# Turning the prefix rows with transfers: 28 of 32 chunk transposes moved from TensorE and ScalarE to SyncE's queue

## The chip, the cores and the metric

The kernel runs as one program on all 8 cores of one Trainium2 chip. Each core works on 4096 tokens (32 chunks of 128) of a batch of 4 sequences of 8192 tokens; no core waits for another. The metric is the device time of the slowest core, in microseconds. Three runs of the kernel before gave 2010.17, 2005.88 and 2065.18, median 2010.17. The execution that the profile comes from took 2002.74, and the span between the first and the last instruction of its slowest core (core 7) is 2001.2.

## What is computed

A decoder block on a residual stream of width 1024. The part that the change touches is retention, a linear recurrence with one state per head that runs through the whole sequence:

```
h = RMSNorm(x);  k_r, v_r = h @ W_in[:, keys], h @ W_in[:, values]      # 4 heads, 128 and 256 wide
kv_n    = (k_r * decay * dk**-0.5).T @ v_r        # per chunk n of 128 tokens
state_n = exp(log_gamma*128) * state_(n-1) + kv_n # per head, 128 x 256
o_n     = inner(q, k, v) + (q * decay) @ state_(n-1)
```

After it come a sliding-window attention with sinks, gates, an output projection, two further RMSNorms and a squared-ReLU MLP of width 4096.

## The kernel before, in words

Two cores share a sequence. The second one needs the retention state at its first token, so every core first runs a **prefix** over the 32 chunks ahead of its own (zeros for a first half). Then come four more stages: `first` (projections, retention, window attention, chunk by chunk), `second` (mixers' output), `up` and `down` (the MLP). Each engine has its own program, written out by hand; semaphores tie them together. The order on an engine is the order in the code.

The prefix doesn't form the values. It uses the product's associativity: the state is (k.T @ h) @ W_v, so the prefix sums k.T against the raw rows, `nt` (1024 x 512), and multiplies by the value weights once at the end. Per chunk `i`:

* GpSimd loads rows in pairs of chunks `p = i // 2` (`load(p)`, L522 to L528): 1 MB of float32 is read and cast to bf16 on the way into `xb`, a ring of 8 pairs. GpSimd's transfers go through the software queue, q0. Behind some of the pairs stand eight weight transfers each (`weights`, L530, and L554).
* TensorE turns the 128 x 1024 rows by eight identity products into a PSUM bank (`tr(i)`, L387 to L394), ScalarE copies the bank to `pxT[i % 2]` (L443), and TensorE multiplies by the key weights (`keys(i)`, L396 to L405, 8 matmuls of 512 columns).
* ScalarE sums the squares of the rows (L436), VectorE makes three small operations of it (L462 to L467) and scales the keys into `pkd` (L473).
* `outer(gi, ft)` (L407 to L415) multiplies the rows of four chunks (group `gi`) by their `pkd`, for one of eight slices `ft` of the width; two of them stand behind each `keys(i)` from i = 4 on, and VectorE adds each into `nt` (L481, L484). The last group's eight stand at the end.
* On every third chunk VectorE centres a block of the value weights (`centre(k)`, L487 to L500; k = 0 to 7 at i = 5, 8, ..., 26). SyncE loads these blocks (`wvf`, 512 KB each, L587) on its own hardware queue, q1.

`load(p)` for p of 8 and more waits for `outer` of the group that read the ring's slot (`pe_pn`), so a pair is asked for some nine chunks ahead of its use.

Of the kernel before, what the change touches and what calls it, by code (L numbers as in the profile page):

```python
# [7 lines left out]
BF16 = mybir.dt.bfloat16  # L8
# [6 lines left out]
NX = 32  # L15
# [2 lines left out]
QR, KR, VR, GR, QS, KS, VS = 0, 512, 1024, 2048, 3072, 3584, 3712  # L18
NSF, NSM = 13, 9
NU = 52  # L20


def _consts(first_half):
# [61 lines left out]
def build():  # L85
# [40 lines left out]
    bankh = [b[:].bitcast(BF16) for b in bank]  # L126

    sb = Sb(nc)
# [47 lines left out]
    xs = sb.ring(2, [128, D], BF16, "xs")  # L176
    bias = sb([128, 8, 256], BF16, "bias")
    sg = sb.ring(2, [128, 1024], F32, "sg")
    Sbf = sb.ring(2, [128, 1024], BF16, "Sbf")
    qrT = sb.ring(2, [128, 4, 128], BF16, "qrT")  # L180
    krT = sb.ring(2, [128, 4, 128], BF16, "krT")
# [25 lines left out]
    pss = sb.ring(4, [128, 8], F32, "pss")  # L207
    vm = sb.ring(2, [128, 4], F32, "vm")
    pxT = sb.ring(2, [128, 8, 128], BF16, "pxT")
    assert sb.off <= top  # L210


# [161 lines left out]
                 (7, 2, 3, ALU.add))  # L374
    DOWN_COPIES = ((2, 0), (5, 3))

    def part_at(s):
        return 64 * (s // 2 + 1) if s < 16 else 512 + 16 * ((s - 16) // 2 + 1)

# [4 lines left out]
    def pe_prefix(pe):  # L384
        pe.wait_ge(ld_ident, 16)

        def tr(i):  # L387
            pe.wait_ge(ld_xp[i // 2 % 8], 16 * (i // 16 + 1))
            if i >= 2:
                pe.wait_ge(ac_pxT, i - 1)  # L390
            for k in range(8):
                ins = pe.transpose(out=bankh[i % 2][:, k * 128:(k + 1) * 128],
                                   in_=xb[i // 2 % 8][:, i % 2, k * 128:(k + 1) * 128], identity=ident[:])
            ins.then_inc(pe_ptr, 1)  # L394

        def keys(i):  # L396
            pe.wait_ge(ac_pxT, i + 1)
            if i == 0:
                pe.wait_ge(ve_wk, 8)
            if i >= 2:  # L400
                pe.wait_ge(ve_pkd, i - 1)
            for k in range(8):
                ins = pe.matmul(bank[2 + i % 2][:], lhsT=pxT[i % 2][:, k, :], rhs=wk[:, k, :],  # L403
                                start=(k == 0), stop=(k == 7))
            ins.then_inc(pe_pk, 1)  # L405

        def outer(gi, ft):  # L407
            n = 8 * gi + ft
            pe.wait_ge(ve_pkd, min(4 * gi + 4, NX))
            if n >= 4:  # L410
                pe.wait_ge(ve_pn, n - 3)
            for i in range(4 * gi, min(4 * gi + 4, NX)):
                ins = pe.matmul(bank[4 + n % 4][:], lhsT=xb[i // 2 % 8][:, i % 2, ft * 128:(ft + 1) * 128],  # L413
                                rhs=pkd[i % 8][:], start=(i == 4 * gi), stop=(i == min(4 * gi + 3, NX - 1)))
            ins.then_inc(pe_pn, 1)  # L415

        tr(0)
        tr(1)
        for i in range(NX):
            keys(i)  # L420
            if i + 2 < NX:
                tr(i + 2)
            if i >= 4:
                outer(i // 4 - 1, 2 * (i % 4))
                outer(i // 4 - 1, 2 * (i % 4) + 1)
        for ft in range(8):
            outer(NGX - 1, ft)

    def act_prefix(act):
        for i in range(NX):  # L430
            act.wait_ge(ld_xp[i // 2 % 8], 16 * (i // 16 + 1))
            if i >= 1:
                act.wait_ge(ac_pss, i)
            if i >= 4:
                act.wait_ge(ve_prd, i - 3)
            act.activation(out=junk[:], in_=xb[i // 2 % 8][:, i % 2, :], func=AF.Square,  # L436
                           accum_out=pss[i % 4][:, 0:1]).then_inc(ac_pss, 1)
            act.wait_ge(pe_ptr, i + 1)
            if i >= 2:
                act.wait_ge(pe_pk, i - 1)  # L440
            if i == 20 or i == 24:
                act_squares(act, -1 if i == 20 else 0)
            act.copy(out=pxT[i % 2][:], in_=bankh[i % 2][:, 0:1024].rearrange("p (k t) -> p k t", k=8)  # L443
                     ).then_inc(ac_pxT, 1)
        for ft in range(8):
            act.wait_ge(ve_pn, 8 * (NGX - 1) + ft + 1)
            act.activation(out=ntb[:, ft, :], in_=nt[:, ft, :], func=AF.Copy, scale=gT[:, ft:ft + 1]).then_inc(ac_nb, 1)
# [68 lines left out]
    def pool_prefix(pool):  # L516
        pool.memset(epst[:], EPS).then_inc(po_init, 1)
        pool.memset(nhalf[:], -0.5).then_inc(po_init, 1)
        for i in range(3):
            pool.memset(vs[i][:], 1.0).then_inc(po_init, 1)  # L520

        def load(p):  # L522
            if p >= 8:
                pool.wait_ge(pe_pn, 8 * ((p - 8) // 2 + 1))
                pool.wait_ge(pe_ptr, min(2 * (p - 8) + 2, NX))
                pool.wait_ge(ac_pss, min(2 * (p - 8) + 2, NX))
            pool.dma_start(out=xb[p % 8][:], in_=xp_d[p * 256:p * 256 + 256, :].rearrange("(c p) d -> p c d", p=128)
                           ).then_inc(ld_xp[p % 8], 16)  # L528

        def weights(w, c0, c1):  # L530
            for k in range(8):
                pool.dma_start(out=winA[:, k, c0:c1], in_=w_in_d[k * 128:(k + 1) * 128, c0:c1]).then_inc(w, 16)

        load(0)
        pool.wait_ge(ld_wkf[0], 64)
        load(1)
        pool.wait_ge(ld_wkf[1], 64)
        load(2)
        load(3)
        for k in range(8):  # L540
            pool.tensor_copy(out=winA[:, k, KR:KR + 512], in_=wkf[:, k, :]).then_inc(po_kr, 1)
        pool.wait_ge(ld_sk, 16)
        pool.tensor_scalar(out=nsink[:], in0=nsink[:], scalar1=-1.0, scalar2=None, op0=ALU.mult).then_inc(po_init, 1)
        for p in range(4, 16):
            pool.wait_ge(pe_ptr, 2 * (p - 4) + 1)
            load(p)
            if p == 5:
                weights(ld_ksvs, KS, KS + 256)
            if p == 8:
                weights(ld_qr, QR, QR + 512)  # L550
            if p == 10:

                for k in range(8):
                    pool.dma_start(out=winA[:, k, QS:QS + 512], in_=w_qs_d[k * 128:(k + 1) * 128, :]).then_inc(ld_qs, 16)  # L554
            if p == 12:
                weights(ld_gr, GR, GR + 512)
            if p == 14:
                weights(ld_gr, GR + 512, GR + 1024)
        pool_root(pool, -1)
        pool_root(pool, 0)  # L560

    def sp_prefix(sp):
        sp.dma_start(out=ident[:], in_=c_id_d[:, :]).then_inc(ld_ident, 16)
        sp.dma_start(out=gT[:], in_=gT_d[:, :]).then_inc(ld_gT, 16)
        sp.dma_start(out=c_pd[:], in_=c_pd_d[:, :]).then_inc(ld_gT, 16)
        for k in range(8):
            sp.dma_start(out=wkf[:, k, :], in_=w_in_d[k * 128:(k + 1) * 128, KR:KR + 512]).then_inc(ld_wkf[k // 4], 16)
        sp.dma_start(out=nsink[:], in_=sinks_d[0:1, :].partition_broadcast(128)).then_inc(ld_sk, 16)

        sp.wait_ge(ve_wk, 8)  # L570
        sp.wait_ge(po_kr, 8)
        for k in range(8):
            if k >= 2:
                sp.wait_ge(ve_wv, k - 1)
            if k == 2:
                for t_, d_ in ((c_dt, c_dt_d), (c_ge, c_ge_d)):
                    sp.dma_start(out=t_[:], in_=d_[:, :]).then_inc(ld_c1, 16)
                sp.dma_start(out=ktab[:], in_=c_kt_d[0:1, :].partition_broadcast(128)).then_inc(ld_c1, 16)
            if k == 3:
                sp.dma_start(out=bias[:], in_=c_bias0_d[:, :].rearrange("p (h k) -> p h k", h=8)).then_inc(ld_c1, 16)  # L580
            if k == 4:
                sp.dma_start(out=gpre[:], in_=g_pre_d[0:1, :].partition_broadcast(128)).then_inc(ld_c1, 16)
            if k == 5:
                load_rows(sp, -1)
            if k == 6:
                load_rows(sp, 0)
            sp.dma_start(out=wvf[k % 2][:], in_=w_in_d[k * 128:(k + 1) * 128, VR:VR + 1024]).then_inc(ld_wv[k % 2], 16)  # L587

    def pe_first(pe):
# [13 lines left out]
        def qr(c):  # L605
            pe.wait_ge(ld_xT[c % 3], xT_at(c))
            if c == 0:
                pe.wait_ge(ld_qr, 128)
                pe.wait_ge(ac_pxT, NX)
            else:  # L610
                pe.wait_ge(ac_v, 2 * c - 1)
            for t in range(4):
                ins = feat(c, QR, 0, t, lambda k: winA[:, k, QR + t * 128:QR + (t + 1) * 128])
            ins.then_inc(pe_qr, 1)
# [935 lines left out]
    def pe_up(pe):  # L1550
# [15 lines left out]
        for n in range(NQ):  # L1566
# [1 line left out]
            a = 3 * (n % 2)  # L1568
            x, y = hb[g % 2], hT[g % 2]
            if g == 0:  # L1570
                pe.wait_ge(ld_wt[q], 16)
            if q == 0:
                pe.wait_ge(ld_hT[g % 2], 16 * (g // 2 + 1))
                pe.wait_ge(ve_hb, 5 * (g + 1))
# [314 lines left out]
    def pe_down(pe):  # L1889

        def product(g, p, b, first, lhs):
            if g == 0:
                pe.wait_ge(ld_wt[p], 48)
            for k in range(16):
                ins = pe.matmul(bank[b][:], lhsT=lhs(k // 2, k % 2), rhs=wv[p][k // 8][:, k % 8, :], start=(first and k == 0),  # L1895
                                stop=(k == 15), skip_group_check=not first)
# [268 lines left out]
```

## Time and profile before

| | us |
|---|---|
| median of three runs | 2010.17 |
| the profiled execution, its time | 2002.74 |
| its slowest core, first to last instruction | 2001.2 |
| the prefix on that core, to the end of the last `outer` | 146.3 |
| TensorE busy over the span | 1940.2 (97%) |

The page divides the span into 40 slices of 50 us; the prefix takes the first three. TensorE's busy share, DMA's busy share and the granted clock can be read for any stretch. The DMA share is the time that all packets took, divided by 16 engines and the stretch; as packets can overlap, it can be over 1. Bytes are those written, so a transfer that casts from float32 to bf16 reads twice what is shown. In the rows a mean of a matmul's time counts its way through the array; the distance between two starts is what it costs when they follow one another.

### The profile page before, as it was taken

Reading aid. Unit: us, or ns where it says so; the run is one execution under the profiler, and the core shown is the slowest. Engines: PE = TensorE matmul, PEld = TensorE weight load, DVE = VectorE, ACT = ScalarE, POOL = GpSimd, SP = SyncE. Lnnn points to the kernel's source line nnn. Section 1 sums busy time; section 2 is a strip of 40 time slices with the busy share of each in tenths; the row PEclk is TensorE's granted clock in tenths of the full one; section 3 lists DMA queues with packets and bytes.
Section 4 is the critical chain, followed back from the end, with each engine's and each line's share of the span. In section 5 each row is a group of like instructions: output and inputs, shape, how many; then the busy total and the mean of one; then the engine's idle time right before and its main releaser. Section 6 shows DMA issues by size and latency. Waiting matters only on the chain.

```text
span 2001.2 us, 49713 instructions; the slowest of 8 cores (1991.5 to 2001.2 us)
## 1 busy us (share of the span) xinstructions
PE 1940.2 (97%) x16428; PEld 1366.1 (68%) x16428; DVE 1182.2 (59%) x2283; ACT 838.6 (42%) x1820; POOL 786.3 (39%) x1008
## 2 busy tenths in 40 slices
PE   6998999999999999999999999999999999999997
PEld 3556667677777787787877878888888744444443
DVE  4875777777777634444443455666665555555553
ACT  4544555555555423233232336666666511111111
POOL 3403544444442245455522223666663222222221
PEclk9999999999999999999999999999999999999999
DMA  9959898988878996988446547566666874444441
GB/s 173 203 101 164 198 207 196 206 200 199 189 190 157 168 244 171 249 210 205 143 139 170 115 159 242 169 185 185 188 187 197 276 276 169 170 178 169 169 178 64
DMA packets 343578, 368.00 MB, mean 184 GB/s; under 512 B 214816, under 2 KB 269216, under 8 KB 338464
## 3 DMA queue, kind: packets, MB, share of 16 engines
q1 hardware_dynamic: 323712, 324.96, 59.2%
q0 software_dynamic: 15296, 22.55, 8.0%
q10 hardware_dynamic: 4320, 17.30, 2.6%
q8 instruction: 138, 2.26, 0.5%
q14 instruction: 112, 0.92, 0.2%
HBM read 210.87 MB, written 125.83 MB: 168 GB/s over the span
## 4 chain that ended last, share of the span: by engine, by line
PE 81%; DMA 6%; DVE 4%; issue 4%; ACT 3%; SPq 1%; POOL 0%; DVEq 0%; ACTq 0%; POOLq 0%
PE bank L1895 19%; PE bank L1556 12%; PE bank L1217 11%; PE bank L601 10%; PE bank L1210 8%; PE bank L595 7%; PE bank L1272 5%; DMA PTs<-P 2%; PE bank L403 2%; PE bank L413 2%; DMA xb<-xprev 1%; DMA u_s<-uo 1%; DVE uf L1715 1%; ACT P L824 1%; PE bank L720 1%
## 5 line engine op out<-in xcount | busy, mean ns | idle before, releaser
L1556 PE MATMUL bank<-hb,wu 128*128 128x256 bf16 x2560 | 303.7, 272 | 10.7 <-DVE hb L1680 4.6
L1895 PE MATMUL bank<-wv,uc 128*128 128x512 bf16 x1280 | 281.5, 379 | 0.3 <-issue 0.3
L1556 PEld LDWEIGHTS bank<-hb,wu 128*128 128x128 bf16 x2560 | 246.5, 98 | 49.1 <-issue 18.9
L601 PE MATMUL bank<-winA,xT 128*128 128x512 bf16 (+1 forms) x1288 | 247.7, 347 | 1.3 <-issue 1.3
L1217 PE MATMUL bank<-xTg,wg 128*128 128x256 bf16 x2048 | 235.3, 273 | 0.0
L1895 PEld LDWEIGHTS bank<-wv,uc 128*128 128x128 bf16 x1280 | 125.2, 98 | 151.5 <-issue 0.7
L1217 PEld LDWEIGHTS bank<-xTg,wg 128*128 128x128 bf16 x2048 | 200.6, 98 | 27.2
L595 PE MATMUL bank<-xT,winA 128*128 128x128 bf16 x3336 | 202.4, 219 | 1.7 <-DMA xT<-xs 1.7
L595 PEld LDWEIGHTS bank<-xT,winA 128*128 128x128 bf16 x3336 | 189.2, 98 | 9.1 <-issue 1.8
L601 PEld LDWEIGHTS bank<-winA,xT 128*128 128x128 bf16 x1288 | 114.0, 98 | 109.2 <-issue 3.0
L1419 POOL TENSOR_TENSOR mT<-t,t 128x512 bf16<-128x512 f32 x64 | 81.2, 1269 | 193.9 <-DVE t L1378 193.9
L1556 PE MATMUL bank<-hT,wu 128*128 128x256 bf16 x1024 | 132.7, 272 | 1.3 <-ACT ud L1618 1.0
L2037 POOL TENSOR_TENSOR dss<-dss 128x1 f32<-128x1 f32 x32 | 13.5, 423 | 292.6 <-ACT junk L1940 292.6
L824 ACT ACTIVATE P<-bank,nm 128x256 bf16<-128x256 f32 x256 | 105.5, 471 | 47.4 <-DVE nm L918 44.7
L1769 POOL TENSOR_TENSOR uo<-u 128x512 bf16<-128x512 f32 x64 | 68.5, 1070 | 142.8 <-ACT u L1622 142.8
L1210 PE MATMUL bank<-retTg,wro 128*128 128x256 bf16 x1024 | 122.2, 272 | 0.1
L1895 PE MATMUL bank<-wv,uT 128*128 128x512 bf16 x512 | 115.7, 379 | 0.0
L1272 PE MATMUL bank<-wo,mT 128*128 128x512 bf16 x512 | 113.3, 379 | 1.1 <-POOL mT L1419 1.1
L1707 DVE TENSOR_TENSOR ud<-ud,bank 128x512 f32<-128x512 f32 x64 | 44.0, 687 | 115.4 <-ACT ud L1618 95.1
L1375 DVE TENSOR_TENSOR t<-bank,sgr 128x512 f32<-128x512 f32 x64 | 44.2, 691 | 112.6 <-PE bank L1210 112.3
L918 DVE CUSTOM_DVE_ANT_0 bank<-bank,bias,nsink 128x256 f32<-128x256 f32 x256 | 108.7, 487 | 1.6 <-PE bank L691 1.5
L1556 PEld LDWEIGHTS bank<-hT,wu 128*128 128x128 bf16 x1024 | 99.3, 98 | 15.1 <-issue 3.8
(139 smaller groups left out, 3272.1 us busy)
## 6 DMA issues: line engine op xcount, KB each, us to landing
uT<-u_s SPq DMA_DIRECT2D x16, 2048.0 KB, 8.9
u_s<-uo SPq DMA_DIRECT2D x104, 256.0 KB, 3.4
xin<-x SPq DMA_DIRECT2D x32, 512.0 KB, 5.6
xres<-x SPq DMA_DIRECT2D x32, 512.0 KB, 5.6
out<-xres SPq DMA_DIRECT2D x32, 512.0 KB, 3.7
cx<-out SPq DMA_DIRECT2D x16, 1024.0 KB, 4.9
out<-cx SPq DMA_DIRECT2D x32, 512.0 KB, 2.9
wv<-wv_s SPq DMA_DIRECT2D x14, 1024.0 KB, 9.6
```

Of the source, the lines that this page charges most:

```text
L595: ins = pe.matmul(bank[b][:, t * 128:(t + 1) * 128], lhsT=lhs(k), rhs=xT[c % 3][:, k, :], start=(k == 0), stop=(k == 7))
L601: ins = pe.matmul(bank[b][:, off:off + n], lhsT=xT[c % 3][:, k, :], rhs=winA[:, k, c0:c0 + n], start=(k == 0), stop=(k == 7))
L824: ins = act.activation(out=P[:, half, g * 2 + r, :], in_=bank[(6 if half == 0 else 4) + g][:, r * 256:(r + 1) * 256], func=AF.Exp, scale=- ...
L918: dve.tensor_tensor_reduce(out=s, in0=s, in1=bias[:, h, :], scale=1.0, scalar=nsink[:, h:h + 1], op0=ALU.add, op1=ALU.min, accum_out=nm[c ...
L1210: ins = pe.matmul(bank[b][:, t * 256:(t + 1) * 256], lhsT=w[:, k, c0 + t * 128:c0 + (t + 1) * 128], rhs=src[:, k, :], start=(k == 0), stop ...
L1217: ins = pe.matmul(bank[b][:, t * 256:(t + 1) * 256].rearrange("p (c t) -> p c t", c=2), lhsT=wg[:, k, c0 + t * 128:c0 + (t + 1) * 128], rh ...
L1272: ins = pe.matmul(bank[4 + 2 * cc + ct][:], lhsT=mT[g % 2][:, dt, cc * 128:(cc + 1) * 128], rhs=wo[:, dt, ct * 512:(ct + 1) * 512], start= ...
L1375: dve.tensor_tensor(out=t1[n % 2][:], in0=bank[2][:], in1=sgr[n % 2][:], op=ALU.mult).then_inc(ve_t1, 1)
L1419: pool.tensor_tensor(out=mT[g % 2][:, 2 * j:2 * j + 2, :].rearrange("p k t -> p (k t)"), in0=t1[n % 2][:], in1=t2[n % 2][:], op=ALU.add).t ...
L1556: ins = pe.matmul(bank[b][:, t * 256:(t + 1) * 256], lhsT=wu[q][:, p - 1, k, t * 128:(t + 1) * 128], rhs=rhs(k), start=(first and t == 0 a ...
L1769: pool.tensor_tensor(out=uo[n % 3][:, k, k, :], in0=src[n % 2][:], in1=src[n % 2][:], op=ALU.mult).then_inc(po_q, 1)
L1895: ins = pe.matmul(bank[b][:], lhsT=lhs(k // 2, k % 2), rhs=wv[p][k // 8][:, k % 8, :], start=(first and k == 0), stop=(k == 15), skip_grou ...
```

## The change

`pxT` becomes a ring of four. Chunks 0 to 3 (`TD = 4`) are turned as before. For chunks 4 to 31 the function `turn(i)` on SyncE issues one transfer that transposes 128 x 1024 bf16 from `xb` to `pxT[i % 4]`; it waits for the rows and, for the ring, for `keys(i-4)`. `keys(i)` waits for that transfer (`ld_wt`, whose later uses in the MLP stages are offset by `px_all`). ScalarE keeps only the squares. GpSimd's loads of pairs 4 and up wait for the squares (`ac_pss`) in place of the transposes (`pe_ptr`). The `wvf` loads are interleaved: `values(k)` stands behind `turn(3k+2)`.

```diff
+TD = 4
-            pe.wait_ge(ac_pxT, i + 1)
+            if i < TD:
+                pe.wait_ge(ac_pxT, i + 1)
+            else:
+                pe.wait_ge(ld_wt[i % 4], px_at(i))
...
-                ins = pe.matmul(bank[2 + i % 2][:], lhsT=pxT[i % 2][:, k, :], rhs=wk[:, k, :],
+                ins = pe.matmul(bank[2 + i % 2][:], lhsT=pxT[i % 4][:, k, :], rhs=wk[:, k, :],
...
-            if i + 2 < NX:
+            if i + 2 < TD:
                 tr(i + 2)
...
+            if i >= TD:
+                continue
+            act.wait_ge(pe_ptr, i + 1)
...
-            pool.wait_ge(pe_ptr, 2 * (p - 4) + 1)
+            pool.wait_ge(ac_pss, 2 * (p - 4) + 1)
...
+        def turn(i):
+            sp.wait_ge(ld_xp[i // 2 % 8], 16 * (i // 16 + 1))
+            if i >= 4:
+                sp.wait_ge(pe_pk, i - 3)
+            sp.dma_start_transpose(out=pxT[i % 4][:], in_=xb[i // 2 % 8][:, i % 2, :]).then_inc(ld_wt[i % 4], 16)
...
+        for i in range(2, NX):
+            if i >= TD:
+                turn(i)
+            k = (i - 2) // 3
+            if i % 3 == 2 and k < 8:
+                values(k)
```

The order on **SyncE**, from the first `wvf` load on. Before:

```order
L587 DMA wvf_145<-w_in 128x1024 [waits ve_wk,po_kr]
L587 DMA wvf_146<-w_in 128x1024
L577 DMA c_dt_74<-c_dt 128x512 [waits ve_wv]
L577 DMA c_ge_59<-c_ge 128x4
L578 DMA ktab_88<-c_kt 128x512
L587 DMA wvf_145<-w_in 128x1024
L580 DMA bias_102<-c_bias 128x2048 [waits ve_wv]
L587 DMA wvf_146<-w_in 128x1024
```

And now:

```order
L604 DMA wvf_145<-w_in 128x1024 [waits ve_wk,po_kr]
L587 DMA_TRANSPOSE pxT_155<-xb_128 128x8x128 [waits ld_xp2,pe_pk]
L587 DMA_TRANSPOSE pxT_156<-xb_128 128x8x128 [waits ld_xp2,pe_pk]
L604 DMA wvf_146<-w_in 128x1024
L587 DMA_TRANSPOSE pxT_157<-xb_129 128x8x128 [waits ld_xp3,pe_pk]
L587 DMA_TRANSPOSE pxT_158<-xb_129 128x8x128 [waits ld_xp3,pe_pk]
L587 DMA_TRANSPOSE pxT_155<-xb_130 128x8x128 [waits ld_xp4,pe_pk]
L594 DMA c_dt_74<-c_dt 128x512 [waits ve_wv]
L594 DMA c_ge_59<-c_ge 128x4
L595 DMA ktab_88<-c_kt 128x512
L604 DMA wvf_145<-w_in 128x1024
```

The 28 transposing transfers stand in one queue with the eight weight blocks, one block behind every third of them.

The order on **TensorE** for one chunk in the middle of the prefix. Before:

```order
L403 MATMUL bank<-wk_134,pxT_156 128x512 [waits ac_pxT,ve_pkd]
L403 MATMUL bank<-wk_134,pxT_156 128x512 x7
L392 MATMUL bank<-ident_43,xb_130 128x128 [waits ld_xp4,ac_pxT]
L392 MATMUL bank<-ident_43,xb_130 128x128 x7
L413 MATMUL bank<-pkd_135,xb_126 128x512 [waits ve_pkd,ve_pn]
L413 MATMUL bank<-pkd_136,xb_126 128x512
L413 MATMUL bank<-pkd_137,xb_127 128x512
L413 MATMUL bank<-pkd_138,xb_127 128x512
```

And now:

```order
L414 MATMUL bank<-wk_134,pxT_157 128x512 [waits ld_wt2,ve_pkd]
L414 MATMUL bank<-wk_134,pxT_157 128x512 x7
L424 MATMUL bank<-pkd_135,xb_126 128x512 [waits ve_pkd,ve_pn]
L424 MATMUL bank<-pkd_136,xb_126 128x512
L424 MATMUL bank<-pkd_137,xb_127 128x512
L424 MATMUL bank<-pkd_138,xb_127 128x512
```

Eight transposes per chunk are gone, and the wait in front of the keys is for a transfer now.

## Rows read from the trace of the kernel before

**Rows 1.** The page: span, and busy time of each engine.

```profile
span 2001.2 us, 49713 instructions; the slowest of 8 cores (1991.5 to 2001.2 us)
PE 1940.2 (97%) x16428; PEld 1366.1 (68%) x16428; DVE 1182.2 (59%) x2283; ACT 838.6 (42%) x1820; POOL 786.3 (39%) x1008
```

**Rows 2.** Stretches: length, busy PE, PEld, DVE, ACT, POOL; granted clock, DMA share, GB/s.

```profile
20.00:40.00 20.00, 20.00 (x129) 10.71 (x128) 10.78 (x28) 13.26 (x21) 10.51 (x19) 1.00 1.07 183
40.00:60.00 20.00, 20.00 (x124) 10.31 (x123) 16.71 (x38) 10.80 (x16) 5.69 (x10) 1.00 1.06 182
60.00:80.00 20.00, 20.00 (x124) 10.29 (x123) 16.71 (x37) 10.80 (x17) 8.47 (x15) 1.00 1.08 197
80.00:100.00 20.00, 20.00 (x124) 10.24 (x122) 16.93 (x34) 11.94 (x18) 9.87 (x18) 1.00 1.09 215
100.00:120.00 20.00, 19.42 (x120) 9.89 (x119) 16.08 (x37) 11.08 (x18) 1.10 (x3) 1.00 1.06 166
120.00:140.00 20.00, 19.54 (x109) 9.49 (x108) 17.36 (x37) 5.91 (x9) 0.00 (x0) 1.00 0.18 34
```

**Rows 3.** Timeline: one chunk on TensorE, and a wait for a row load.

```profile
41.29 1.89 PE L403 MATMUL bank<-wk,pxT 128*128 128x512 bf16 x8
43.02 0.61 PE L392 MATMUL bank<-ident,xb 128*128 128x128 bf16 x8
43.47 1.89 PE L413 MATMUL bank<-pkd,xb 128*128 128x512 bf16 x8
45.19 1.89 PE L403 MATMUL bank<-wk,pxT 128*128 128x512 bf16 x8
110.07 0.61 PE L392 MATMUL bank<-ident,xb 128*128 128x128 bf16 x8 [0.58 <-DMA xb<-xprev]
```

**Rows 4.** Timeline, VectorE over three chunks, one of them with a centring.

```profile
76.17 0.15 DVE L462 TENSOR_SCALAR pss<-pss 128x1 f32<-128x1 f32 x1
78.97 0.14 DVE L462 TENSOR_SCALAR pss<-pss 128x1 f32<-128x1 f32 x1
81.76 0.14 DVE L462 TENSOR_SCALAR pss<-pss 128x1 f32<-128x1 f32 x1
83.67 0.69 DVE L484 TENSOR_TENSOR nt<-bank,nt 128x512 f32<-128x512 f32 x1 [0.22 <-PE bank L413]
84.53 0.69 DVE L484 TENSOR_TENSOR nt<-bank,nt 128x512 f32<-128x512 f32 x1 [0.17 <-DVE nt L484]
87.87 0.15 DVE L462 TENSOR_SCALAR pss<-pss 128x1 f32<-128x1 f32 x1
```

**Rows 5.** DMA from 130 to 137 us: one transposing transfer of 128x1024 alone.

```profile
DMA packets 1056, 0.26 MB, mean 37 GB/s; under 512 B 1056, under 2 KB 1056, under 8 KB 1056
q1 hardware_dynamic: 1056, 0.26, 19.3%
xT<-xs SPq DMA_TRANSPOSE x1, 3.1
```

**Rows 6.** DMA by queue, 20 to 60 and 60 to 100 us: packets, MB, share.

```profile
q0 software_dynamic: 3541, 4.63, 77.7%
q1 hardware_dynamic: 998, 2.62, 28.3%
xb<-xprev POOLq DMA_DIRECT2D x6, 512.0 KB, 15.7
...
q0 software_dynamic: 3680, 4.49, 75.8%
q1 hardware_dynamic: 1018, 3.68, 32.3%
xb<-xprev POOLq DMA_DIRECT2D x6, 512.0 KB, 23.2
wvf<-w_in SPq DMA_DIRECT2D x4, 512.0 KB, 11.4
```

**Rows 7.** The chain of waits around the end of the prefix: start, us, what.

```profile
82.16 27.67 DMA xb<-xprev
136.14 1.27 DVE xs L879
139.26 7.07 PE bank L413 x32
146.33 0.45 PE bank L595 x8
```

**Rows 8.** DMA by queue in three stretches of 2 us: 22, 26 and 92.

```profile
q0 software_dynamic: 177, 0.33, 101.9%
...
q1 hardware_dynamic: 98, 0.39, 77.3%
q0 software_dynamic: 43, 0.06, 26.7%
...
q1 hardware_dynamic: 86, 0.35, 58.6%
q0 software_dynamic: 104, 0.14, 45.3%
```

**Rows 9.** Timeline: last chunk's keys; the first keys, after TensorE's wait.

```profile
135.19 1.89 PE L403 MATMUL bank<-wk,pxT 128*128 128x512 bf16 x8
18.88 3.57 PE L403 MATMUL bank<-wk,pxT 128*128 128x512 bf16 x8 [6.46 <-DVE wk L454]
```

**Rows 10.** Stretches of 2 us in stage `first`, columns as in Rows 2.

```profile
178.00:180.00 2.00, 0.65 (x17) 0.59 (x18) 1.03 (x3) 0.00 (x0) 2.00 (x3) 1.00 1.05 79
180.00:182.00 2.00, 1.79 (x6) 0.68 (x7) 1.79 (x8) 0.00 (x0) 1.76 (x4) 0.51 0.95 86
```

More of the change, by code:

```diff
@@ L178, in build @@
     sg = sb.ring(2, [128, 1024], F32, "sg")
+    sbf_at = sb.off
     Sbf = sb.ring(2, [128, 1024], BF16, "Sbf")
@@ L209, in build @@
     pxT = sb.ring(2, [128, 8, 128], BF16, "pxT")
+    pxT += [sb.at(sbf_at + 2048 * i, [128, 8, 128], BF16, "pxT") for i in range(2)]
     assert sb.off <= top
@@ L375, in build, with px_at @@
     DOWN_COPIES = ((2, 0), (5, 3))
+    def px_at(i):
+        return 16 * len(range(TD + (i - TD) % 4, i + 1, 4))
+    px_all = [px_at(NX - 4 + (i - NX) % 4) for i in range(4)] + [0] * 4
     def part_at(s):
@@ L437, in act_prefix @@
                            accum_out=pss[i % 4][:, 0:1]).then_inc(ac_pss, 1)
-            act.wait_ge(pe_ptr, i + 1)
-            if i >= 2:
-                act.wait_ge(pe_pk, i - 1)
             if i == 20 or i == 24:
                 act_squares(act, -1 if i == 20 else 0)
-            act.copy(out=pxT[i % 2][:], in_=bankh[i % 2][:, 0:1024].rearrange("p (k t) -> p k t", k=8)
+            if i >= TD:
+                continue
+            act.wait_ge(pe_ptr, i + 1)
+            if i >= 4:
+                act.wait_ge(pe_pk, i - 3)
+            act.copy(out=pxT[i % 4][:], in_=bankh[i % 2][:, 0:1024].rearrange("p (k t) -> p k t", k=8)
                      ).then_inc(ac_pxT, 1)
@@ L524, in load @@
                 pool.wait_ge(pe_pn, 8 * ((p - 8) // 2 + 1))
-                pool.wait_ge(pe_ptr, min(2 * (p - 8) + 2, NX))
+                pool.wait_ge(pe_ptr, min(2 * (p - 8) + 2, TD))
                 pool.wait_ge(ac_pss, min(2 * (p - 8) + 2, NX))
@@ L568, in sp_prefix, with values @@
         sp.dma_start(out=nsink[:], in_=sinks_d[0:1, :].partition_broadcast(128)).then_inc(ld_sk, 16)
-        sp.wait_ge(ve_wk, 8)
-        sp.wait_ge(po_kr, 8)
-        for k in range(8):
+        def turn(i):
+            sp.wait_ge(ld_xp[i // 2 % 8], 16 * (i // 16 + 1))
+            if i >= 4:
+                sp.wait_ge(pe_pk, i - 3)
+            sp.dma_start_transpose(out=pxT[i % 4][:], in_=xb[i // 2 % 8][:, i % 2, :]).then_inc(ld_wt[i % 4], 16)
+        def values(k):
             if k >= 2:
@@ L587, in sp_prefix @@
             sp.dma_start(out=wvf[k % 2][:], in_=w_in_d[k * 128:(k + 1) * 128, VR:VR + 1024]).then_inc(ld_wv[k % 2], 16)
+        sp.wait_ge(ve_wk, 8)
+        sp.wait_ge(po_kr, 8)
+        for i in range(2, NX):
[4 more added lines that the diff above has]
+                values(k)
     def pe_first(pe):
@@ L608, in qr @@
                 pe.wait_ge(ld_qr, 128)
-                pe.wait_ge(ac_pxT, NX)
+                pe.wait_ge(ac_pxT, TD)
             else:
@@ L1570, in pe_up @@
             if g == 0:
-                pe.wait_ge(ld_wt[q], 16)
+                pe.wait_ge(ld_wt[q], px_all[q] + 16)
             if q == 0:
@@ L1892, in product @@
             if g == 0:
-                pe.wait_ge(ld_wt[p], 48)
+                pe.wait_ge(ld_wt[p], px_all[p] + 48)
             for k in range(16):
```

## The prediction

> **What bounds the kernel now.** I read the page first: TensorE is busy for 97% of the span and no other engine for more than 59% [rows 1], so over the whole kernel time comes off TensorE's path or not at all. The change touches the prefix alone, 146.3 us on the profiled core, where the next stage's matmuls take over [rows 7], so I then read that stage by stretches. From 20 to 100 us TensorE is busy throughout, and VectorE is close behind with 16.7 of 20 us. But one more column stands at its limit: the DMA share is 1.06 to 1.09 until 120 us and then 0.18 [rows 2]. The 16 engines have packets all the time up to TensorE's chunk 26, and are nearly idle while it does the rest, because the ring lets row loads run about nine chunks ahead. Even so they are barely on time: one row load took 27.67 us to land and stands in the chain of waits [rows 7], and TensorE waited 0.58 us for it at 110 us [rows 3]. So two resources carry the prefix, TensorE with 3.9 us per chunk, and the transfers, which end 26 us before the stage does. The change takes work from the first and gives it to the second.
>
> **What TensorE gives back.** In one chunk the keys start at 41.29, the transposes at 43.02, the outer products at 43.47 and the next keys at 45.19 [rows 3]. The period is 3.90 us, of which the eight transposes take 0.45. Of 28 chunks that is 28 x 0.45 = 12.6 us, if nothing else becomes the bound. VectorE does: three chunks with one centring take 76.17 to 87.87 = 11.7 us there, and its waits for TensorE in them (such as 0.22, [rows 4]) sum to about 0.6 us, so alone it would need 11.1, or 3.70 per chunk. Centrings run through chunk 26. So chunks 4 to 27 gain at most 3.90 - 3.70 = 0.20 each (4.8 us), the last four 0.45 each (1.8 us): 6.6 us in all. ScalarE's copies (28) go too, which costs and brings nothing: with 10.8 to 13.3 of 20 us it isn't the bound [rows 2]. Loads that wait for the squares in place of the transposes start a little earlier; nothing, since the slots of pairs 8 and up wait for outer products anyway.
>
> **What the transfers cost.** One transfer of this very shape ran alone in the trace: 1056 packets, 19.3% of 7 us, so 1.35 us of all 16 engines, and 3.1 us from issue to landing [rows 5]. 28 of them are 37.8 us of the 16 engines. At the share that the stretch before sustains, 1.07 [rows 2], that is 35.3 us of time. With the same loads and no idle time, transfers that now end at 120 us end at 155.3. The last transpose lands about 3.1 - 1.35 = 1.8 us behind that, at 157. From the last chunk's keys to the end of the last outer product it takes 146.3 - 135.2 = 11.1 us [rows 7, 9]. The prefix ends at 168 in place of 146.3: **+22 us**. Put otherwise: the reserve is 146.3 - 11.1 - 1.8 - 120 = 13.4 us, the work added is 35.3. The gain on TensorE is lost in waits. This is the floor of the case in which transposes cost the engines what they cost alone.
>
> Here a rule speaks the other way. The Trainium skill (Advanced Engine Details and Errata, X-Bar Transpose) says transposing transfers are as fast as plain ones on this chip, at 350 to 400 GB/s. Rows 5 don't agree: 0.26 MB in 1.35 us is 195 GB/s. By the rule, at 375, the term would be an estimated 28 x 0.70 / 1.07 = 18 us, and the prefix would end about 5 us later than before.
>
> **What idle time adds.** The floor has the engines never idle. Two things break that. First, ring and order: SyncE issues `turn(i)` only when `keys(i-4)` is done, and each third transpose stands behind a 512 KB block in q1, which takes 11.4 us to land [rows 6]; three periods of 3.9 are 11.7. Second, q0 and q1 share the engines. If they alternate packet by packet while both have work, a transpose of 66 packets per engine lets 66 of q0's through, 177 of which filled 16 engines for 2 us [rows 8], or 0.18 us each. It would take some 66 x (0.02 + 0.12) = 9 us, 0.12 being the mean of q0's large and small packets: 0.777 x 40 us x 16 / 3541 = 0.14 each [rows 6], less the overlap. Row loads then run ahead until the ring is full, and later the transposes run alone with the engines half idle. For a group of four chunks (15.6 us now) q0 has 0.767 x 15.6 = 12 us of work. Within these 12 us, stretched by 1.3 transposes to 13 or 14, the other 2.7 chunks wait; they follow at VectorE's 3.7, 10 us. That is 23.7 in place of 15.6, +8.1 for each of six groups: **+49 us** as the ceiling. The contested stretches lie between: q1 got 98 packets to 43 of q0 at 26 us, and 86 to 104 at 92 us [rows 8]; but these were large packets, not a transpose's small ones. I take a third of the way from 22 to 49, since q1 held 57 to 77% of the time in both: +10 on top of the floor.
>
> **The sum.** 2002.7 (the profiled execution) + 22 + 10 = 2034.7. The later stages shift whole: their first work waits for the last outer products, as now, and the transposes for stage `first` stand behind `turn(31)` on SyncE, which is issued when `keys(27)` is done, so they aren't late. The median of the three runs is 7.4 us above the profiled execution, another run 3.1 above; between them lies 2037 to 2042, and I say **2037**.
>
> **Rivals.**
>
> *Forecast: the transfers take over as the bound*, +22 to +45 on 2002.7 and 3 to 4 more for the median: 2027 to 2052. Chance 0.50.
>
> *A, the transposes fit in, and it gets faster.* Place: the DMA engines from 20 to 120 us. A share of 1.07 may mean packets that wait for the memory, not engines that are full. For it: q0 wrote 0.33 MB in 2 us, so read 0.66, 330 GB/s [rows 8], and a transfer inside the core's own buffer would not queue for that memory. Against: packets of 0.18 us fill the engines' time with hardly any overlap. The Trainium skill has the mechanism (DMA: Bandwidth & Descriptors, Where 436 GB/s comes from): memory binds transfers from HBM at about 358 GB/s per core, transfers within SBUF go up to 435; no row here separates the two. It decides if a transpose costs the loads under 0.5 us: then 28 x 0.5 / 1.07 = 13 us fit into the reserve of 13.4. Time: -6.6, so 1996, or about 2000 as a median. Chance 0.20.
>
> *B, loads and transposes take turns*, the ceiling above: 2002.7 + 49 = 2052, as a median 2055. For it rows 8's 86 to 104, against it 98 to 43. Chance 0.22.
>
> *C, the clock goes too.* TensorE would be busy for 3.45 of some 5.1 us per chunk. After a wait the first eight key matmuls took 3.57 in place of 1.89 [rows 9], and behind a stretch of 0.65 busy in 2 us the granted clock was 0.51, the 1.2 GHz level [rows 10]. At that level a chunk's 16 matmuls take 2 x 3.45 = 6.9 us, more than the transfers need. If it held for the prefix: 28 x (6.9 - 3.9) = +84, so 2087. The other side: the clock was back after a few us there. Chance 0.05. (The Trainium skill, TensorE: Matmul & The Clock Gate, HAM oscillation, describes waits for data that drop the clock again and again; by that rule it is this case.)
>
> The last 0.03 is for what I haven't thought of.
>
> **How the numbers follow.** The runs tell about 2% from no change, 40 us, so 1970 and 2050. Faster by that much has no case: 0.01. Slower is B (0.22), C (0.05) and the upper end of the forecast (0.06): 0.33. The rest, 0.66, is within 2%. Below 2010 lies A with 0.20, so the range must reach it: **1996 to 2066**, which leaves out C and the far end of B. The forecast's own range is its 2027 to 2052.
>
> **What would show it.** TensorE's period in the prefix: 3.9 becomes 5 on average, with waits in front of the keys for `pxT<-xb`. The DMA share stays above 1 until about 155 us and the next stage starts at 170 to 180. The first transposes land in 5 to 10 us, those after the last row load in 3 to 4. Row loads p of 12 and up are issued 15 us later than now. In case A the period is 3.7, the share stays at 1.07 but bytes rise, and the stage ends at 140. In case B transposes land in 9 us and more while q0 has work, in alternation with stretches under 0.5 of DMA share. In case C the granted clock shows 0.5. I'd be wrong in the step that matters if the 1.35 us of a lone transfer isn't what it costs in a crowd.

## The result and the profile after

| us | before | after |
|---|---|---|
| median (4 runs each) | 2011.08 | 2061.59 |
| lowest | 2005.88 | 2055.41 |
| the profiled execution | 2002.74 | 2055.97 |
| end of the prefix, mean of the 8 cores | 146.4 | 198.3 |
| span, mean of the 8 cores | 1997.7 | 2050.1 |

The changed kernel takes 1.028 times as long, with an interval of 1.0252 to 1.0307: slower by more than 2%. Executions of the same kernel that were disturbed are left out of the ratio. The prefix became 51.9 us longer and the whole span 52.4, so the loss lies in the prefix, and the later stages only shift.

The head of the page after (core 3 was the slowest), to be held against [rows 1]:

```profile
span 2054.4 us, 49207 instructions; the slowest of 8 cores (2042.8 to 2054.4 us)
PE 1936.0 (94%) x16204; PEld 1352.6 (66%) x16204; DVE 1184.3 (58%) x2283; ACT 812.8 (40%) x1792; POOL 785.9 (38%) x1008
```

TensorE has 224 matmuls fewer, but its share of the span fell from 97% to 94%. The stretches of 20 us, columns as in [rows 2]:

```profile
20.00:40.00 20.00, 9.64 (x48) 4.33 (x48) 5.50 (x18) 9.86 (x16) 11.64 (x21) 0.84 1.09 171
40.00:60.00 20.00, 17.39 (x67) 7.12 (x68) 10.05 (x22) 2.50 (x5) 0.00 (x0) 0.82 0.88 161
60.00:80.00 20.00, 10.56 (x48) 4.33 (x47) 12.23 (x27) 5.54 (x10) 5.69 (x10) 1.00 1.17 205
80.00:100.00 20.00, 10.69 (x49) 4.43 (x48) 10.11 (x21) 3.45 (x6) 5.71 (x10) 0.96 1.15 165
100.00:120.00 20.00, 16.75 (x64) 6.63 (x64) 12.98 (x25) 4.58 (x8) 5.70 (x10) 0.87 1.19 185
120.00:140.00 20.00, 12.53 (x48) 4.88 (x48) 10.54 (x23) 4.59 (x8) 5.70 (x10) 0.91 1.24 188
140.00:160.00 20.00, 11.01 (x49) 4.61 (x50) 9.87 (x20) 3.45 (x6) 2.33 (x4) 1.00 1.25 176
160.00:180.00 20.00, 19.73 (x92) 8.83 (x91) 16.54 (x37) 4.60 (x8) 0.00 (x0) 1.00 0.51 78
```

Where TensorE and VectorE had 20 and 16.7 us of work in 20, they have, from 60 to 100 us, 10.6 and 10 to 12. Until 160 the DMA share is higher, up to 1.25, but for 0.88 from 40 to 60. Only then does the prefix run at full speed. What TensorE waited for, as us in total, times and the longest; and what the tile `pxT` says of its transfers: what one issue took of SyncE (least, median and most, in ns), and the us from issue to landing:

```profile
PE bank L414 <- DMA pxT<-xb: 51.4, 16, 11.7
```

```profile
L587 SPq DMA_TRANSPOSE pxT<-xb x28: 1215/2604/10057, 26.2 to 172.2; - x28
DMA to landing us min/median/max: 3.0/12.8/20.6
```

The transposes land 12.8 us after their issue as a median, 20.6 at worst, where the lone one of [rows 5] took 3.1. The other seven cores waited 41.7 to 51.5 us for `pxT`. In the chain of waits they stand where [rows 7] had one row load:

```profile
28.30 20.63 DMA pxT<-xb
69.45 10.00 SPq L587
...
85.42 14.22 DMA pxT<-xb
116.08 17.70 DMA pxT<-xb
142.90 16.69 DMA pxT<-xb
189.37 7.07 PE bank L424 x32
```

**Why a transpose takes so long** is in the counts of packets, by queue: packets, MB, share. Each pair of lines is one stretch of 2 us, at 42 (mostly row loads in q0), 70 (weights in q0) and 38 us (weights of half the width); the last two lines are the stretches at 50 and 158, with q0 empty or nearly so:

```profile
q0 software_dynamic: 205, 0.36, 95.6%
q1 hardware_dynamic: 203, 0.05, 19.4%
...
q0 software_dynamic: 308, 0.29, 94.9%
q1 hardware_dynamic: 312, 0.07, 33.9%
...
q0 software_dynamic: 501, 0.23, 87.0%
q1 hardware_dynamic: 502, 0.12, 50.6%
...
q1 hardware_dynamic: 1742, 0.43, 108.2%
...
q1 hardware_dynamic: 2032, 0.50, 115.0%
```

While both queues have work, they get the same number of packets, whatever the size of a packet. A row load writes 2 KB packets, and the mean packet of q0 took 0.15 us there (0.956 x 2 us x 16 / 205); those of a transpose have 248 B on the mean. So beside row loads a transpose gets 203 of its 1056 packets in 2 us and needs 10.4 us; beside weights, whose packets are smaller, 312 and 6.8 us; alone 1742 and 1.2 us. The Trainium skill (DMA: Bandwidth & Descriptors, Issuing engines are not separate DMA queues) says that transfers of SyncE and GpSimd run on the same 16 engines and interleave; the trace agrees, with 205 to 203 as the measure of it.

What it does to the stage can be read on TensorE: start, us, and in brackets the idle time before.

```profile
41.36 3.57 PE L414 MATMUL bank<-wk,pxT 128*128 128x512 bf16 x8 [11.71 <-DMA pxT<-xb]
44.72 3.19 PE L424 MATMUL bank<-pkd,xb 128*128 128x512 bf16 x8
...
72.73 1.89 PE L414 MATMUL bank<-wk,pxT 128*128 128x512 bf16 x8 [3.06 <-DMA pxT<-xb]
...
79.81 1.89 PE L414 MATMUL bank<-wk,pxT 128*128 128x512 bf16 x8 [3.46 <-DMA pxT<-xb]
...
86.79 1.89 PE L414 MATMUL bank<-wk,pxT 128*128 128x512 bf16 x8 [3.37 <-DMA pxT<-xb]
...
163.28 1.89 PE L414 MATMUL bank<-wk,pxT 128*128 128x512 bf16 x8
165.01 1.89 PE L424 MATMUL bank<-pkd,xb 128*128 128x512 bf16 x8
166.74 1.89 PE L414 MATMUL bank<-wk,pxT 128*128 128x512 bf16 x8
```

Beside weights, two chunks follow at 7.1 us (72.73, 79.81), the time of one transpose there; with q0 empty at 3.46 (163.28, 166.74), TensorE's own pace.

Not every wait on this core is turn-taking. The next chunk came at 86.79, after 7.0 us again, but q0 was nearly empty by then: from 82 to 84 it moved 6 packets, and q1 only 184, at a share of 102.8%, so 0.18 us each (1.028 x 2 us x 16 / 184), where a transpose's take 0.02 alone. From 136 to 146 something like it happened. The three waits behind these stretches (3.37, 3.16 and 3.60 us) are 10.1 of the 51.4. What slows the packets there is open.

GpSimd asks for row loads 8, 10, 12 and 14 here:

```profile
60.36 0.71 POOL L540 DMA_DIRECT2D xb<-xprev  x1 [27.58 <-PE bank L424]
...
84.11 0.73 POOL L540 DMA_DIRECT2D xb<-xprev  x1 [18.05 <-PE bank L424]
...
112.14 0.73 POOL L540 DMA_DIRECT2D xb<-xprev  x1 [22.32 <-ACT junk L447]
...
134.29 0.73 POOL L540 DMA_DIRECT2D xb<-xprev  x1 [16.45 <-PE bank L424]
```

A group of four chunks takes (134.29 - 60.36) / 3 = 24.6 us; before it took 15.6. It is a cycle: row loads and weights arrive, transposes crawl and TensorE starves; q0 runs dry, the transposes left mostly finish at once, TensorE catches up and frees slots of the ring, and the next loads start. From 54 to 56 us no DMA engine moved a packet, and the share of 40 to 60 is 0.88.

The account of core 3: 16 waits of 51.4 us, less 28 x 0.45 = 12.6 for the transposes that are gone, plus 7.4 us of longer matmuls behind waits (3.57 and 3.19 above where others take 1.89, and the like at 99.96 and 128.31), plus 1.1 us of later start and 0.5 more of other waits: 47.8 of the 50.1 us between the 146.3 of [rows 7] and the 196.4 at which its prefix ends. The other 2.3 I can't assign.

### The profile page after: what moved, and what is told of

Its sections match the earlier page's. It is cut to its first block, busy times and chain, and to the rows that moved or that the text cites. A ratio compares the mean times of both kernels' runs of the same rounds, so it can differ in the third digit from the quotient of the medians.

```text
span 2054.4 us, 49207 instructions; the slowest of 8 cores (2042.8 to 2054.4 us)
## 1 busy us (share of the span) xinstructions
PE 1936.0 (94%) x16204; PEld 1352.6 (66%) x16204; DVE 1184.3 (58%) x2283; ACT 812.8 (40%) x1792; POOL 785.9 (38%) x1008
## 4 chain that ended last, share of the span: by engine, by line
PE 73%; DMA 9%; DVE 5%; issue 4%; ACT 3%; SPq 3%; POOL 1%; ACTq 0%; DVEq 0%; POOLq 0%
PE bank L1921 18%; PE bank L1243 11%; PE bank L627 10%; PE bank L1236 8%; PE bank L621 7%; PE bank L1582 7%; PE bank L1298 5%; DMA pxT<-xb 3%; DMA u_s<-uo 2%; DMA PTs<-P 2%; PE bank L424 1%; DVE uf L1741 1%; SPq L587 1%; DMA uin<-w_down 1%; PE bank L414 1%
## 5 line engine op out<-in xcount | busy, mean ns | idle before, releaser
L414 PE MATMUL bank<-wk,pxT 128*128 128x512 bf16 x256 | 66.1, 405 | 57.9 <-DMA pxT<-xb 51.4
```

The costliest lines, as they stand in the source:

```text
L414: ins = pe.matmul(bank[2 + i % 2][:], lhsT=pxT[i % 4][:, k, :], rhs=wk[:, k, :], start=(k == 0), stop=(k == 7))
```

## The experiments

The theory from here on (T, **turn-taking**): while both queues have work, the engines serve them packet by packet in turn; what a transpose costs is the time of 66 packets of the other queue. Its rival (E, **engine time**) is the prediction's floor: a transpose costs the 16 engines 1.35 us wherever it runs, and the sum of all packets sets the pace. Others were the depth of the ring, the value blocks ahead of transposes in q1, and the clock. Unless said otherwise a diff is against the changed kernel. The kernel before, on the same chip, took 2004.44 beside the runs on row loads, on weights, the first with spare transposes and `TD = 18`; 2003.79 beside the second one with spare transposes, the ring of eight, the value blocks and `TD = 28`; 2007.98 beside the other four. But for `TD = 28` and the last version, a time is that of one execution. "Prefix" is its mean end over the cores (146.4 before, 198.3 after).

### Taking q0's work away

The row loads of pairs 8 to 15 left out:

```diff
         def load(p):
             ...
+            if p >= 8:
+                return
             pool.dma_start(out=xb[p % 8][:], in_=xp_d...
```

> Changed kernel, with the row loads of pairs 8 to 15 left out (chunks 16 to 31 work on the rows that lie in the ring), so from about 60 us on the software queue holds only the weights. Turn-taking theory: a transposing transfer is slow only while the software queue has packets, since the engines take one packet of each queue in turn. Chunks 16 to 31 then run at 3.7 us but for short stretches with weights, and the prefix ends at 150 to 160 us in place of 196. Theory of the queue itself (a transfer of this kind from this ring, behind value blocks, is slow whatever else runs): 28 transfers still take 5 to 6 us each and the prefix ends at 185 or later. Clock theory (TensorE's lower clock holds the prefix back): the same as the first, as the waits go.

2025.17, prefix 169.9: 28 us of the 52 came back. That is 10 us later than T's range of 150 to 160: the weights alone still starve the transposes.

```profile
PE bank L414 <- DMA pxT<-xb: 26.5, 6, 10.7
```

Six waits are left, at 39.6, 47.2, 65.5, 74.2, 97.5 and 130.7: during the first pairs, and behind each issue of weights (58.4, 83.6, 103.4, 117.2).

The other half: the rows as in the change, but all 40 weight transfers behind the last row load:

```diff
-            if p == 5:
-                weights(ld_ksvs, KS, KS + 256)
-            if p == 8:
-                weights(ld_qr, QR, QR + 512)
...
+        weights(ld_ksvs, KS, KS + 256)
+        weights(ld_qr, QR, QR + 512)
...
         pool_root(pool, -1)
```

> Changed kernel, with all 40 weight transfers of the software queue issued behind the last row load. The row loads alone are 4096 of its 9216 packets. Turn-taking: the number of software packets between two transposes falls, each with its turn; at most half the packets remain, so half of the 51 us of waits, 20 to 25 us, goes from the rows' stretch; the weights then stand in the way of the last transposes or of the next stage, giving back up to 40 us x 0.3. Prefix end 170 to 185. Theory that the bytes count (the engines are simply full): the same bytes before the end, prefix end unchanged at 190 to 200.

2042.31, prefix 188.9, with 42.5 us of waits in 11. Only 9 of 52 us came back. That misses T's range of 170 to 185, and is close to the 190 to 200 of full engines, so this run doesn't speak for T. q0 had the same packets to move before the end: moving its work isn't taking it away.

Both together: no row loads after pair 7, and weights only behind `keys(27)`, so that q0 is empty for most of the prefix:

```diff
+            if p >= 8:
+                return
...
+        pool.wait_ge(pe_pk, 28)
+        weights(ld_ksvs, KS, KS + 256)
```

> Changed kernel with the software queue all but empty: no row loads for pairs 8 to 15 (stale rows are used) and all weight transfers behind the last keys but four. Turn-taking: after the first eight pairs no transpose meets a row packet; the 10 to 15 us of waits before 50 us remain, then VectorE's 3.7 us per chunk; prefix end 155 to 160. If transposes were slow by themselves or behind the value blocks, waits would go on after 60 us and the end would be 170 or later.

2029.86, prefix 172.7, which needs care. It misses T's range of 155 to 160 and by itself fits the rival's 170 or later. But the 40 weight transfers stand ahead of GpSimd's square root for the next stage's first rows. VectorE waits for it (14.6 us, until 156.9) ahead of the last chunks' keys, and TensorE for VectorE, an artefact of my edit; without it the prefix would end at some 160, an estimate (172.7 - 12.6).

```profile
PE bank L414 <- DMA pxT<-xb: 20.8, 5, 16.5
PE bank L414 <- DVE pkd L486: 12.6, 1, 12.6
```

The other waits: 16.5 us while the first pairs land, and then, with q0 empty, 4.3 us in four. From 66.76 to 132.12 the keys of 19 chunks start, 18 periods of 3.63 us. Here TensorE in 80 to 100 us:

```profile
80.00:100.00 20.00, 18.32 (x84) 7.80 (x82) 17.08 (x40) 7.94 (x14) 0.00 (x0) 1.00 0.74 166
```

So on an empty q0 the change does what it says, and at VectorE's pace. Twelve transposes from 80 to 120 us landed in 5.2 us (median).

### Adding the transposes and nothing else

Engine time and turn-taking differ most where nobody waits for the transposes. Against the kernel before: 28 transposes of a constant tile into spare ones, TensorE's own kept, value blocks 2 to 7 not loaded.

```diff
+        def turn(i):
+            ...
+            sp.dma_start_transpose(out=spare[i % 2][:], in_=idle[:]).then_inc(ld_sp[i % 2], 16)
...
+        for i in range(2, NX):
+            if i >= 4:
+                turn(i)
```

> Kernel before, with 28 transposing transfers of the same size added on the same queue that nobody on TensorE waits for (from a constant tile into two spare tiles; value blocks 2 to 7 aren't loaded, the centrings use what lies there). Turn-taking: transposes take their 20 ns per packet and no more from the loads; TensorE keeps 3.9 us per chunk and the prefix ends at 146 to 150, though single transposes take 7 to 13 us to land while row loads run. Engine-time theory (my floor, each costs the engines 1.35 us or more of their time): the last row loads land 20 us later or more and the prefix ends at 155 to 165.

2043.18, and its total tells little of the question: `load_rows` for the next stage stood behind the spare transposes in SyncE's order. ScalarE waited 48.0 us for its first rows, and TensorE, behind it, 43.0:

```profile
ACT sq L809 <- DMA xin<-xprev: 48.0, 1, 48.0
PE bank L408 <- ACT pxT L448: 43.0, 1, 43.0
```

The second try issues all of SyncE's other loads ahead of them:

> As the run with spare transposes, but SyncE issues all its loads ahead of them (constants, the two row tiles for the next stage, value blocks 0 and 1), so nothing but the DMA engines ties the 28 transposes to the rest. Turn-taking: packets of both queues in equal numbers while row loads run, TensorE keeps 3.90 us per chunk and the prefix ends at 146 to 150 us; the transposes fall behind, one per 7 to 10 us, and end once the loads are through. Engine-time theory (my floor): row loads end at 140 to 155 in place of 120, TensorE waits for rows, prefix end 160 or later.

As there are two spare tiles, at most two of these transposes are under way at a time. 2016.0, prefix 150.4, 4.0 us later than before. One stretch of it, the transposes of 40 to 100 us (count, us to landing), and two queues in 2 us at 90:

```profile
80.00:100.00 20.00, 20.00 (x124) 10.27 (x122) 16.91 (x36) 11.68 (x19) 5.70 (x10) 1.00 1.23 166
```

```profile
spare<-idle SPq DMA_TRANSPOSE x7, 18.3
...
q0 software_dynamic: 137, 0.27, 89.9%
q1 hardware_dynamic: 139, 0.04, 21.6%
```

E was said to ask for a prefix beyond 160, and it ended at 150. But the end alone doesn't decide between T and E. Only nine spare transposes were issued from 20 to 120 us, while q0 had work, and the others after it, the last close to 159. Nine of them are 12 us of the engines (9 x 1.35), and the six value blocks left out are as much, by an estimate from [rows 8]: 0.39 MB took 0.773 x 2 us, so 512 KB take 2.1. By E too the prefix would hardly have moved.

What speaks for T is what q0 moved in the meantime. From 60 to 80 us it wrote 3.09 MB beside 2309 packets of q1, the packets of 2.2 transposes; the kernel before, with q0 almost alone from 100 to 120 us, wrote 2.77. TensorE was busy for all of 20 us, and the row loads came nearly in time (one wait of 5.5 us on the slowest core, none on core 1). It was the transposes that crawled: seven were issued in 60 us, and each took 18.3, two at a time, packets again one to one. So beside the loads a transpose takes many times its own time, and little of theirs. The other 8 us of the total are a wait of 9.9 for `xT`, the next stage's own transpose, behind the last spare ones.

### Changing the size of a packet

If turns are by packet and not by byte, shorter packets in q0 must let more of q1's through in the same time. Each load of 1024 columns as two of 512:

```diff
-            pool.dma_start(out=xb[p % 8][:], in_=xp_d...
+            for h in range(2):
+                pool.dma_start(out=xb[p % 8][:, :, h * 512:(h + 1) * 512], in_=xp_d...
```

> Changed kernel, with each row load split into two transfers of 512 columns: the software queue's row packets become 1 KB instead of 2 KB written, twice as many. Turn-taking: a transpose's 66 turns pass behind shorter packets. Against row packets of 2 KB the changed kernel shows some 200 packets of each queue in 2 us (10 us per transpose); it becomes 300 (7 us). The queue as a whole has more to do (4096 more packets of some 0.11 us less half of the old 0.18, about 10 us). Single transposes in the rows' stretches land in two thirds of the time; the prefix end moves little, 185 to 200. If bytes and not packets were shared, the rate of a transpose beside row loads would stay at 200 packets in 2 us.

2058.67, prefix 199.6. At 42 us, where the change had 205 and 203:

```profile
q0 software_dynamic: 410, 0.29, 92.2%
q1 hardware_dynamic: 403, 0.10, 37.4%
```

Turns are by packet: the counts are still equal, though q0's packets are shorter. The stretch shows more than a doubling of the row loads' packets gives, as part of q0's are 512 B ones of weights (0.29 MB in 410 packets is 0.7 KB each). At 36 us, where q0's have 1 KB, the counts are 248 and 249. A transpose landed in 8.6 us (median) in place of 12.8, but q0 moved 0.29 MB at 42 us in place of 0.36. The stage's time stayed, with 57.0 us of waits in 8.

### Depth, order in q1 and the clock

A ring of eight `pxT` in place of four, so that SyncE may run eight chunks ahead:

```diff
-            if i >= 4:
-                sp.wait_ge(pe_pk, i - 3)
+            if i >= 8:
+                sp.wait_ge(pe_pk, i - 7)
```

> Changed kernel with pxT as a ring of eight: seven transposes can be issued ahead. Turn-taking (a rate, 66 turns per transpose): issuing earlier doesn't make them faster; waits shift but the prefix ends within 10 us of 196. Latency theory (a transpose takes 12.8 us to land and four in flight are too few: 12.8 / 4 = 3.2 plus the way through SyncE): eight cover it, the waits for pxT fall under 15 us and the prefix ends at 150 to 165.

2053.8, prefix 196.6. The waits stay:

```profile
PE bank L414 <- DMA pxT<-xb: 51.0, 10, 14.2
```

So it is a rate, not a latency that a deeper ring could hide.

Value blocks 2 to 7 not loaded, so that no block stands ahead of a transpose in q1:

```diff
-            sp.dma_start(out=wvf[k % 2][:], in_=w_in_d...
+            if k < 2:
+                sp.dma_start(out=wvf[k % 2][:], in_=w_in_d...
```

> Changed kernel with value blocks 2 to 7 not loaded (the centrings work on what lies there). If each third transpose is late because it stands behind a 512 KB block in its queue, the waits for pxT fall from 51 us to under 20 and the prefix ends at 160 to 170. Turn-taking: a block is only 8 packets per engine against 66 of a transpose, so 6 x 8 of some 1900 packets go; prefix end 188 to 194.

2049.17, prefix 188.3, waits of 45.6 us in 8. The blocks are about 10 of the 52 us, the most that T's range allows (188 to 194).

Eight matmuls without use ahead of each wait up to chunk 25, which keep TensorE busy:

```diff
+                if i < 26:
+                    for k in range(8):
+                        pe.matmul(bank[i % 2][:], lhsT=ident[:], rhs=wk[:, k, :], start=True, stop=True)
                 pe.wait_ge(ld_wt[i % 4], px_at(i))
```

> Changed kernel with eight idle matmuls of 512 columns (results unused) ahead of each wait for pxT up to chunk 25, to keep TensorE busy in the waits. Clock theory (the lower clock after waits adds to the loss): the granted clock of the prefix rises from 0.82 to 0.96 in the worst stretches to nearly 1.00, and the prefix ends 3 to 7 us earlier, 189 to 193. Turn-taking alone: each of these 22 fillers fits into a wait or is absorbed by the next one, so the end stays at 194 to 200; the clock is then no cause of its own.

2059.22, prefix 197.0. In the best stretch TensorE was busy for 19.89 of 20 us with the clock granted in full:

```profile
60.00:80.00 20.00, 19.89 (x92) 9.11 (x93) 12.05 (x26) 4.59 (x8) 5.70 (x10) 1.00 1.07 163
```

It wasn't so throughout: from 140 to 160 us, behind the last filler, the granted clock was 0.74. From 20 to 160 us the mean over the eight cores rose from 0.85 to 0.94, and the end moved by 1.3 us, not by the 3 to 7 of the clock theory. So the slow matmuls are hardly a cause of their own: a chunk done sooner waits longer for the next transpose. As the fillers take TensorE's time too, the run bounds the clock's part and doesn't measure it.

### Fewer chunks turned by transfers

Only chunks from 18 on (`TD = 18`), then only the last four (`TD = 28`), which turn when q0 is nearly empty:

```diff
-TD = 4
+TD = 18
```

> Changed kernel with TD = 18: chunks 0 to 17 are turned on TensorE, 18 to 31 by transfers. Turn-taking: only those that run against row loads and weights cost, chunks 18 to 26; waits of 3 us each for about eight chunks, less 0.4 x 14 gained: prefix end 160 to 170. A cost per transfer whatever stands beside it: half of 50 us, prefix end 171.

2030.42, prefix 174.6: 28 us for 14 transposes, 2.0 each, where 28 cost 51.9, or 1.85 each. Three waits of 16.0, 4.9 and 8.8 us are the whole of it, at 99.0, 110.0 and 138.4. It misses T's 160 to 170 and is nearer to the 171 of a fixed cost per transfer, so by itself it doesn't separate the two; the next run does, with 0.7 us of the prefix for four transposes.

> Changed kernel with TD = 28: only chunks 28 to 31 are turned by transfers, issued at 108 us and later, when the last row load is nearly through; the kernel before shows the engines idle from 120 us. Turn-taking: at most the first of them waits for a few us; gain 4 x 0.45 = 1.8 us, or no change: ratio 0.998 to 1.001. A cost per transfer (50 us / 28 = 1.8 each): 7 us more, ratio 1.0035.

2006.66 against 2003.79, a ratio of 1.0018 (1.0008 to 1.0029), prefix 147.1. That is between T's 0.998 to 1.001 and the 1.0035 of a fixed cost. Four transposes should bring 1.8 us; one wait takes more:

```profile
125.63 3.40 PE L414 MATMUL bank<-wk,pxT 128*128 128x512 bf16 x8 [2.98 <-DMA pxT<-xb]
```

Last, a version that avoids what was found: `TD = 26`, and the two groups of gate weights behind `keys(27)`:

```diff
-TD = 4
+TD = 26
...
-            if p == 12:
-                weights(ld_gr, GR, GR + 512)
-            if p == 14:
-                weights(ld_gr, GR + 512, GR + 1024)
...
+        pool.wait_ge(pe_pk, 28)
+        weights(ld_gr, GR, GR + 512)
+        weights(ld_gr, GR + 512, GR + 1024)
```

> An attempt to beat the kernel before: TD = 26, and the 16 transfers of the gate weights moved from pairs 12 and 14 behind the last turn, so that the software queue runs empty at some 106 us in place of 120. Chunks 26 to 31 are then turned against an empty queue. Turn-taking: 6 x 0.3 to 0.45 us gained and at most one wait of 3 us as with TD = 28: ratio 0.998 to 1.001. A fixed cost per transfer: 1.002 or more.

2010.15 against 2007.98, 1.0011 (1.0 to 1.0022), prefix 146.9. TensorE waited for no transpose. On the profiled core it waited for VectorE instead, 1.0 and 1.3 us, as the prediction said of the gain. No version here beats the kernel before.

## Where the prediction was right and where wrong

The direction and the resource were right, the size wrong: 2037 was forecast, 2055.97 profiled and 2061.59 as a median came. The step that failed is the choice in "What idle time adds": a third of the way from +22 to +49. It put idle time at 10 us on top of the floor, +32 in all, and the prefix became 50.1 us longer on the profiled core, which in these terms leaves 28 for idle time. The ceiling, rival B, gave a profiled 2052 and was nearly the truth.

* **The floor's premise.** 28 x 1.35 / 1.07 counts engine time as if it were the pace. The change doesn't keep to it: its engines moved nothing from 54 to 56 us, and what q0 moves hardly falls beside a transpose (0.36 MB in 2 us at 42, 0.33 alone in [rows 8]). The 1.35 us is right for a transpose alone (1.2 at 50 us), but in the crowd the transpose itself pays, with 10.4 us. The last sentence of the prediction named this as the step that matters. Floor and ceiling rest on different mechanisms and shouldn't have been blended.
* **The weight on [rows 8].** I took 98 packets to 43 and 86 to 104 as a sign that q1 gets more than its turn. In the change, in every stretch shown in which both queues had work, the counts are equal within 3%. The trace before has such stretches too, beside value blocks: 104 packets of q0 to 100 of q1 at 82 us, 112 to 111 at 94. So the two stretches of [rows 8] were most likely ones in which a queue ran short for part of the 2 us, which is argued, not shown: a count in a stretch says something of turns only if both queues had work all through it.
* **The turn's price.** "Some 9 us" per transpose was right: 10.4 beside rows, 6.8 beside weights. So was the group: 23.7 forecast, 24.6 measured. The landing I expected of the forecast case was 5 to 10; the median is 12.8. Several transposes and a block can stand in q1 together, which would explain it, though no run separates that.
* **Transfers above a share of 1 until 155.** Measured until 160, but for 0.88 from 40 to 60, and at up to 1.25: 1.07 was no ceiling, and the stage isn't paced by that share.
* **The next stage at 170 to 180.** 197.2 on the profiled core. **Row loads of p = 12 and up 15 us later.** 35 for p = 12 (112.14, and 77.24 before), 41 for p = 14 (134.29, and 92.84).
* **VectorE caps the gain at 3.70 per chunk.** Right: 3.63 with q0 empty. The 12.6 us of TensorE would at best have been worth 7.6 (28 x 0.27).
* **The later stages shift whole.** Right: 51.9 of 52.4.
* **Rival A, it fits in.** Half of it holds: the engines do fit transposes in at little cost to the loads. It fell because TensorE needs one every 3.9 us, and beside the loads one takes 6.8 to 10.4. The 350 to 400 GB/s of the Trainium skill for transposing transfers (Advanced Engine Details and Errata, X-Bar Transpose) were not reached either: the two stretches above with q0 empty or nearly so have 0.43 and 0.50 MB in 2 us, about 215 and 250 GB/s.
* **Rival C, the clock.** TensorE went to the lower clock three times on the profiled core, which cost 7.4 us of longer matmuls. In the filler run the mean granted clock was 0.94 in place of 0.85 and the prefix ended 1.3 us earlier, so it was no cause of its own to speak of.

## What to carry to other kernels

The two queues here share the DMA engines packet by packet. Before moving work that an engine waits for onto a second queue, count its packets per engine, multiply by the time of one packet of the queue beside it, and hold that against the period in which it is needed; the time of a lone transfer doesn't tell it. Here 66 x 0.15 = 10 us against 3.9 settled it, and neither a deeper ring nor smaller packets in the other queue changed the end.

A ceiling worked out from a mechanism is to be given the chance of that mechanism, not blended with a floor that rests on another.

An experiment that adds work is to be counted before its end is read: of 28 spare transposes only nine were issued while the other queue had work, and what had been left out to make room weighed as much.

## What the runs showed of the hardware

* The split of packets is even to within 3% and blind to size: 205 to 203, 308 to 312, 501 to 502, 410 to 403, 137 to 139.
* Issuing a transpose keeps SyncE itself: 1.2 us at least, 2.6 as a median, 10.1 at most in the change. What stands behind in its order waits as well: TensorE's 43.0 us in the spare run came from there.
* The DMA share goes to 1.25 over 20 us with small packets beside large ones, so 1.07 didn't mean full engines.
* A transpose's packets can also be slow with the other queue nearly empty: 0.18 us each from 82 to 84 us, against 0.02 alone. What slows them is open.
